# Hybrid decoder layer on eight cores: attention weights loaded once for two tiles of queries, second buffers for queries and gates, and output weights cast from memory to memory

**Trace summary.** One profiled execution on the slowest core, in us unless ns is written; L12 is line 12 of the kernel. 1 busy time (PEld: TensorE's weight loads), 2 busy tenths in 40 slices (PEclk: granted clock), 3 DMA queues, 4 the chain that ended last, 5 costly groups with the idle time before them and its releaser, 6 DMA issues.

```text
span 781.6 us, 14161 instructions; the slowest of 8 cores (763.7 to 781.6 us)
## 1 busy us (share of the span) xinstructions
PE 675.1 (86%) x4464; PEld 355.2 (45%) x4464; DVE 407.9 (52%) x966; ACT 357.8 (46%) x676; POOL 175.7 (22%) x217
## 2 busy tenths in 40 slices
PE   1699799989998998878965638998999999999895
PEld 0256455545554555444433314554444444444442
DVE  3205755798589768747163205753455422332356
ACT  0233446565657565832573404454534455545400
POOL 8001322246235514543163002100210000000000
PEclk9879999999999999999997959999999999999988
DMA  9994698279928991999989999525932240011131
GB/s 105 155 184 89 82 146 128 66 109 113 197 57 130 145 181 20 162 170 145 166 128 234 179 167 147 109 90 172 144 56 84 79 162 1 30 53 28 55 135 81
DMA packets 67719, 91.48 MB, mean 117 GB/s; under 512 B 6848, under 2 KB 58176, under 8 KB 66624
## 3 DMA queue, kind: packets, MB, share of 16 engines
q0 software_dynamic: 59008, 58.46, 53.3%
q1 hardware_dynamic: 8640, 32.12, 12.1%
HBM read 133.30 MB, written 14.68 MB: 189 GB/s over the span
## 4 chain that ended last, share of the span: by engine, by line
PE 66%; DMA 13%; DVE 9%; issue 5%; ACT 3%; POOL 3%; DVEq 0%; ACTq 0%; POOLq 0%; SPq 0%
PE ps L591 17%; PE ps L801 15%; DMA arena<-w_in 10%; PE ps L585 8%; PE ps L758 5%; PE ps L602 3%; DMA arena<-pos 3%; PE ps L724 3%; PE ps L722 3%; PE ps L677 1%; POOL arena L1322 1%; DVE arena L1066 1%; DVE arena L1065 1%; PE ps L689 1%; POOL arena L1361 1%
## 5 line engine op out<-in xcount | busy, mean ns | idle before, releaser
L591 PE MATMUL ps<-arena 128*128 128x512 bf16 x896 | 256.6, 399 | 35.7 <-DMA arena<-xT 16.2
L966 ACT ACTIVATE arena<-ps 128x512 bf16<-128x512 f32 (+1 forms) x176 | 100.3, 577 | 111.2 <-PE ps L724 53.7
L801 PE MATMUL ps<-arena 128*128 128x512 bf16 x512 | 129.2, 386 | 0.8 <-ACT arena L973 0.8
L591 PEld LDWEIGHTS ps<-arena 128*128 128x128 bf16 x896 | 82.5, 102 | 92.9 <-issue 51.9
L585 PE MATMUL ps<-arena 128*128 128x512 bf16 x384 | 94.6, 391 | 18.4 <-DMA arena<-w_in 17.7
L1322 POOL DMA_DIRECT2D arena<-w_in x43 | 38.8, 903 | 181.4 <-PE ps L591 119.7
L758 PE MATMUL ps<-arena 128*128 128x129 bf16 x672 | 67.8, 223 | 7.6 <-ACT arena L966 5.5
L801 PEld LDWEIGHTS ps<-arena 128*128 128x128 bf16 x512 | 46.1, 99 | 49.1 <-issue 9.6
L1361 POOL TENSOR_TENSOR arena<-arena 128x512 bf16<-128x512 f32 x32 | 40.6, 1268 | 117.3 <-DVE arena L1066 117.3
L758 PEld LDWEIGHTS ps<-arena 128*128 128x128 bf16 x672 | 46.6, 99 | 41.7 <-issue 22.7
L862 ACT ACTIVATE arena<-ps 128x512 bf16<-128x512 f32 x64 | 37.6, 595 | 61.0 <-PE ps L585 50.1
(11 more groups left out here) (150 smaller groups left out, 923.0 us busy)
## 6 DMA issues: line engine op xcount, KB each, us to landing
arena<-w_in POOLq DMA_DIRECT2D x39, 1024.0 KB, 12.8
arena<-x SPq DMA_DIRECT2D x16, 512.0 KB, 3.6
y<-arena SPq DMA_DIRECT2D x16, 512.0 KB, 2.6
arena<-xT POOLq DMA_DIRECT2D x7, 1024.0 KB, 18.8
catm_s<-arena SPq DMA_DIRECT2D x4, 1024.0 KB, 7.1
arena<-w_out POOLq DMA_DIRECT2D x4, 1024.0 KB, 30.4
arena<-catm_s SPq DMA_DIRECT2D x4, 1024.0 KB, 6.6
trig_s<-arena SPq DMA_DIRECT2D x4, 512.0 KB, 7.0
```

Source lines behind the costliest of these rows:

```text
L591: mm = pe.matmul(ps[b][:], WR[sl][:, kc, cs], X[xslot(kind, j)[1]][:, kc, :], start=kc == 0, stop=kc == 7)
L801: mm = pe.matmul(ps[b][:], src, WO[:, kc, half * 512:(half + 1) * 512], start=kc == 0, stop=kc == 15)
L966: act.activation(out=E[:, idx % 4, lo:hi], in_=ps[BANK["s", idx]][:, lo:hi], func=AF.Exp, scale=SC128).then_inc(*bank.freed(("s", idx)))
```

**Starting point.**

| | before |
|---|---|
| median of 3 runs | 783.39 us (780.62 to 839.26) |
| the profiled execution | 783.19 us, its slowest core (core 3) has a span of 781.6 us |
| spans of cores 0 to 7 | 768.2, 779.2, 763.7, 781.6, 763.9, 776.0, 777.6, 766.8 us |
| granted TensorE clock, cores 0 to 7 | 0.961, 0.952, 0.958, 0.944, 0.959, 0.954, 0.949, 0.957 |
| busy on core 3 | PE 86%, PEld 45%, DVE 52%, ACT 46%, POOL 22% |
| chain of waits that ended last | PE 66%, DMA 13%, DVE 9%, issue 5%, ACT 3%, POOL 3% |
| issues arena<-w_in (GpSimd queue), 1,024 KB | 39, median 12.8 us to landing |
| issues arena<-w_out (GpSimd queue), 1,024 KB | 4, median 30.4 us to landing |
| issues arena<-catm_s (SyncE queue), 1,024 KB | 4, median 6.6 us to landing |

**Reference program.**

```python
x_m, z_m, q_a, k_a, v_a, z_a, q_c, z_c = _split_cols(x @ w_in, IN_SPLITS)   # 1024,1024, then six of 512
...                                                   # mLSTM group: conv, gates, chunkwise state, norm
out_m = (h + mlstm_skip * x_conv) * jax.nn.silu(z_m)
qa, ka = _rotary(q_a, positions), _rotary(k_a, positions)     # 4 heads of 128
out_a = _moba_attention(qa, ka, v_a) * jax.nn.silu(z_a)       # causal, blocks of 256, own block + top 3 past
out_c = _memory_attention(q_c, mem, w_mem_kv) * jax.nn.silu(z_c)   # 256 memory tokens, 4 heads of 128
mixed = jnp.concatenate([out_m, out_a, out_c], axis=-1) @ w_out    # 2048 x 1024
y = _layer_norm(DEEPNORM_ALPHA * x + mixed, ln_g, ln_b)
```

**Modification.** It has four parts. Each load of a query or gate weight serves two tiles: q and qc for tiles 0 and 1 are projected in stage j = 3, those of tile 2 in tile 1, those of tile 3 ahead of tile 2; za and zc for tiles 0 and 2 ahead of those tiles, for tiles 1 and 3 while tiles 0 and 2 run. QC and the gates Z get more buffers, partly in weight and x slots. The output weights are cast from memory to memory in eight pieces, issued on the GpSimd queue in stages j = 1 and 2, and read back in bfloat16 by one 4 MB transfer of the SyncE queue in tile 0. The waits and the places of the other loads follow.

```diff
...
     wl += [("km", 0, 0), ("vm", 0, 0), ("q", 0, 0), ("qc", 0, 0)]
-    for T in range(4):
-        wl += [("za", 0, T), ("zc", 0, T)] + ([("q", 0, T + 1), ("qc", 0, T + 1)] if T < 3 else [])
+    wl += [("za", 0, 0), ("zc", 0, 0), ("q", 0, 1), ("qc", 0, 1), ("za", 0, 1), ("zc", 0, 1)]
+    slot = [g % 3 for g in range(len(wl) - 4)] + [1, 2, 0, 1]
 
     last = {"xm": 8, "zm": 8, "vm": 2}
+    twice = ("q", "qc", "za", "zc")
 
...
         ev = [(n, ("pj", kind, c, j, s)) for s in range(4)]
-        if c % 4 == min(4, last.get(kind, 4)) - 1:
-            g = wl.index((kind, c // 4, j))
-            if g + 3 < len(wl):
-                ev.append((0, ("ldw", g + 3)))
+        if c % 4 == min(4, last.get(kind, 4)) - 1 and (kind not in twice or j % 2):
+            g = wl.index((kind, c // 4, j // 2 if kind in twice else j))
+            later = [k for k in range(g + 1, len(wl)) if slot[k] == slot[g]]
+            if later and wl[later[0]] != ("za", 0, 1):
+                ev.append((0, ("ldw", later[0])))
         return ev
...
                 fill.append((0, ("trv", j + 1, c // 2)))
+            if j in (1, 2) and c % 2 == 0:
+                fill.append((0, ("castwo", 4 * j - 4 + c // 2)))
         fill.append((0, ("ldx", j + 2)))
...
         else:
-            fill += tiles("km", 0) + tiles("vm", 0) + tiles("q", 0) + tiles("qc", 0)
+            fill += tiles("km", 0) + tiles("vm", 0) + tiles("q", 0) + [(0, ("trl", 1))] + tiles("qc", 0) + tiles("q", 1) + [(0, ("trl", 2))] + tiles("qc", 1)
         plan += weave(main, fill)
...
     for T in range(4):
-        plan += [e for _, e in tiles("za", T) + tiles("zc", T)] + [("ldx", 4 + T + 2)] * (T < 2)
+        if T == 0:
+            plan += [e for _, e in tiles("za", 0) + tiles("zc", 0)] + [("ldx", 6)]
+        elif T == 2:
+            plan += [("ldw", wl.index(("za", 0, 1)))] + [e for _, e in tiles("q", 3) + tiles("qc", 3) + tiles("za", 2) + tiles("zc", 2)]
         end = idx + sum(1 for it in items if it[1] == T)
...
         fill = []
-        if T < 3:
-            fill += [(0, ("trl", T + 1))] + tiles("q", T + 1)
+        if T == 0:
+            fill += tiles("za", 1) + tiles("zc", 1) + [(0, ("ldx", 7))]
+        elif T == 1:
+            fill += tiles("q", 2) + [(0, ("trl", 3))]
+        elif T == 2:
+            fill += tiles("za", 3) + tiles("zc", 3) + [(0, ("ldcat", 2))]
         else:
...
                 o += osl(i)
-            o += [(0, ("ln2", 4 * T - 1))] + ([(0, ("ldcat", T))] if T < 3 else [])
+            o += [(0, ("ln2", 4 * T - 1))] + ([(0, ("ldcat", T))] if T == 1 else [])
             if sel:
...
             fill += o
-        if T < 3:
-            fill += tiles("qc", T + 1)
+        if T == 1:
+            fill += tiles("qc", 2)
         plan += weave(main, fill)
...
         QA = [view(100704, [P, 4, 512]), view(92464, [P, 4, 512])]
-        QC = view(104800, [P, 4, 512])
+        QC = [view(104800, [P, 4, 512]), view(96560, [P, 4, 512])]
         WO = view(108896, [P, 16, 1024])
         XROW = [view(141664, [P, DM], F32), view(145760, [P, DM], F32), view(0, [P, DM], F32), view(4096, [P, DM], F32)]
-        LNG, LNB = view(96560, [P, DM], F32), view(149856, [P, DM], F32)
+        LNG, LNB = view(191104, [P, DM], F32), view(149856, [P, DM], F32)
         GSB = view(158128, [P, 16, 8], F32)
...
         E = view(176560, [P, 4, 512])
-        Z = view(180656, [P, 2, 4 * 512]).rearrange("p g (c d) -> p g c d", c=4)
+        Z = [view(o_, [P, 2, 4 * 512]).rearrange("p g (c d) -> p g c d", c=4) for o_ in (180656, 33024, 180656, 57600)]
         ON = view(188976, [P, 2, 512])
         RD = view(191024, [P, 2, 4], F32)
-        CATA = [view(197168, [P, 8, 512])] * 3 + [view(73984, [P, 8, 512])]
+        CATA = [view(o_, [P, 8, 512]) for o_ in (197168, 197168, 65792, 73984)]
         SELT = [view(84224, [8, 4, 512]), view(154032, [8, 4, 512])]
...
         def wslot(kind, c, j):
-            g = WL.index((kind, c // 4, j))
-            return g, g % 3
+            g = WL.index((kind, c // 4, j // 2 if kind in ("q", "qc", "za", "zc") else j))
+            return g, SLOT[g]
 
...
                         acquire(b, ("O", i, half))
-                        w.wait_ge(*d_wo[3])
-                        w.wait_ge(*d_catl[T // 3][T])
+                        w.wait_ge(*d_wo["w"])
+                        w.wait_ge(*d_catl[T][T])
                         w.wait_ge(*bank.is_free(("ot", 8 * T + 7)))
...
                         else:
-                            dst = Z[:, int(kind == "zc"), c, :]
+                            dst = Z[j][:, int(kind == "zc"), c, :]
                             if j == 0:
...
                                 w.wait_ge(*cbf[14, 3])
+                            elif j == 1:
+                                w.wait_ge(*bank.is_full(("qc", 3, 1)))
+                            elif j == 2:
+                                w.wait_ge(*bank.is_free(("o", 7, 1)))
                             else:
-                                w.wait_ge(*bank.is_free(("o", 8 * j - 1, 1)))
+                                w.wait_ge(*bank.is_full(("zc", 3, 2)))
                         act.activation(out=dst, in_=src[:], func=AF.Silu).then_inc(*bank.freed(key))
...
                         elif kind == "qc":
-                            dst, src_ = QC[:, c, :], src[:]
+                            dst, src_ = QC[j % 2][:, c, :], src[:]
                             if j == 0:
                                 w.wait_ge(*bank.is_free(("tr", 2, 3)))
+                            elif j == 1:
+                                w.wait_ge(*bank.is_full(("U", 15, 3)))
                             else:
-                                w.wait_ge(*bank.is_full(("s", LAST_M[j - 1])))
+                                w.wait_ge(*bank.is_full(("s", LAST_M[j - 2])))
                         elif kind == "km":
...
                     if g >= 3:
-                        k0, p0, j0 = WL[g - 3]
-                        w.wait_ge(*bank.is_full((k0, 1 if k0 == "vm" else 4 * p0 + 3, j0)))
+                        k0, p0, j0 = WL[max(k for k in range(g) if SLOT[k] == SLOT[g])]
+                        w.wait_ge(*bank.is_full((k0, 1 if k0 == "vm" else 4 * p0 + 3, 2 * j0 + 1 if k0 in ("q", "qc", "za", "zc") else j0)))
+                    if (kind, j) == ("za", 1):
+                        w.wait_ge(*bank.is_free(("o", 15, 1)))
                     if kind in ("km", "vm"):
...
                         src = w_in_v[:, :, W_COL[kind] + 512 * part:W_COL[kind] + 512 * part + 512]
-                    load(d_w[g % 3], (g,), WR[g % 3][:], src)
+                    load(d_w[SLOT[g]], (g,), WR[SLOT[g]][:], src)
 
...
                         pool.memset(VM[:, :, :, 128:130], 1.0).then_inc(*pads.inc("vm"))
-                    elif kind == "ldwo":
-                        w.wait_ge(*d_cats[3])
-                        w.wait_ge(*hn[3, 3, 3])
-                        w.wait_ge(*bank.is_free(("tr", 3, 3)))
-                        for q4 in range(4):
-                            load(d_wo, (q4,), WO[:, 4 * q4:4 * q4 + 4, :], w_out_v[:, 4 * q4:4 * q4 + 4, :])
+                    elif kind == "castwo":
+                        load(d_wos, a, wob_d[:, 2 * a[0]:2 * a[0] + 2, :], w_out_v[:, 2 * a[0]:2 * a[0] + 2, :])
 
...
                         w.wait_ge(*hn[3, 3, 3])
-                    elif T < 3:
-                        w.wait_ge(*bank.is_full(("O", 4 * T - 1, 1)))
+                    elif T == 1:
+                        w.wait_ge(*bank.is_full(("O", 3, 1)))
+                    elif T == 2:
+                        w.wait_ge(*bank.is_full(("zc", 3, 3)))
                     else:
                         w.wait_ge(*rot["q", 3, 3])
-                    sp.dma_start(out=CATA[T], in_=catm_d[T]).then_inc(*d_catl[T // 3].inc(T))
+                    sp.dma_start(out=CATA[T], in_=catm_d[T]).then_inc(*d_catl[T].inc(T))
 
...
                     kind, a = ev[0], ev[1:]
-                    if kind == "tra":
+                    if kind == "ldwo":
+                        w.wait_ge(*d_cats[3])
+                        w.wait_ge(*hn[3, 3, 3])
+                        w.wait_ge(*bank.is_free(("tr", 3, 3)))
+                        w.wait_ge(*d_wos[7])
+                        sp.dma_start(out=WO, in_=wob_d).then_inc(*d_wo.inc("w"))
+                    elif kind == "tra":
                         spill_trig(*a)
...
```

More of the change, by code:

```diff
@@ L297, in make_plan @@
     plan.append(("ln2", 15))
-    return plan, wl, items, heads
+    return plan, wl, slot, items, heads
 def build_nc(counts):
@@ L329, in build_nc @@
     trig_d = nc.dram_tensor("trig_s", [4, P, 1024], F32, kind="Internal").ap()
+    wob_d = nc.dram_tensor("wob_s", [P, 16, 1024], BF16, kind="Internal").ap()
     w_in_v = w_in_d.rearrange("(kc p) n -> p kc n", p=P)
@@ L335, in build_nc @@
     memT_v = memT_d.rearrange("(kc p) t -> p kc t", p=P)
-    PLAN, WL, ITEMS, HEADS = make_plan()
+    PLAN, WL, SLOT, ITEMS, HEADS = make_plan()
```

(7 more changed lines are left out.)

**After the run.** Slower: a run takes 5.4% more time than it did.

| | before | after |
|---|---|---|
| median of 4 runs | 782.0 us (779.74 to 839.26) | 823.3 us (820.38 to 825.54) |
| ratio to before | 1 | 1.0536, 95% interval 1.0478 to 1.0594 |
| profiled execution | 783.19 us, span 781.6 us | 825.54 us, span 824.0 us (core 5) |
| spans of the cores | 763.7 to 781.6 us | 798.2 to 824.0 us |

The kernel is 5.4% slower.

A forecast was written before the change was run, and what follows sets the result against it. TensorE was taken to set the time where the change acts, except at the border of query tiles 0 and 1. The sum was 783.4 - 30.5 + 11 = 764 us, taken as 762 us, with a range from 747 to 779 us.

The forecast's parts named there:

- The removed waits: At the border of query tiles 0 and 1: 17.4 + 2.9 + 7.2 = 27.5 us of TensorE time won.
- The 3 us that it added for matmuls behind the shorter wait: At the border of query tiles 0 and 1: about 3 us more won on matmuls slowed behind the shorter wait.
- The price of the casts: Stages 1 and 2: 4.2 MB of casts, 15 us of all transfer engines per stage, counted as 8 us of new waits.
- its other side: Casts delay every weight load of stages 1 and 2, 15 us each; late gate weights cost 8 us; 38 us lost, 791 us.
- the number of matmuls stays: Whole kernel: the change leaves the matmul count as it was; no time was added for it.
- The border has no weights to wait for: Border of tiles 0 and 1: tile 1's gates are projected inside tile 0, so the 17.42 us gate weight wait goes.
- the 4 MB read back: Output weights read back without a cast: 12 us at 0.34 MB per us, expected to be there when tile 1 begins.
- The late gate weights ahead of the third tile: Ahead of tile 2: two gate weights loaded late, under 14 us of query projections, counted as 3 us of waits.

**Why the prediction was wrong.**

The main cause: the casts of the output weights from memory to memory, put into the two mLSTM stages. Taken out of the changed kernel they give back 24.6 us of the 42.7 us (823.3 to 798.7 us); added alone to the kernel before they cost 28.8 us (782.65 to 811.43 us). The forecast was 762 us, faster; it came out at 823.3 us.

- **The removed waits.** The prediction took 27.5 us out of the border between the first two tiles of queries (a 17.42 us wait for a gate weight, 7.18 us behind GpSimd, 2.85 us of slow matmuls). In the first tile alone this is right: with casts and table changes away it took 39.3 us where before, less the query work that moved, is 66.3 us, 27.0 us less. The 3 us that it added for matmuls behind the shorter wait did not show in that.
- **The price of the casts** was sized rightly in transfer time and wrongly as a wait. 15 us of all transfer engines per stage was forecast; in stage 1 the casting queue was busy 72.3% of 75 us before and 78.9% of 91 us after, 17.6 us more, for 2.1 MB. But only 8 us of waits in all were counted for it, beside transfers that are busy 0.77 and 0.79 of the time. This is the failed step: the idle share was no room for the casts. Most of the idle time lay in one piece at the end of each stage (engines busy 0.01 from 220 to 230 us in stage 1), when every slot (one of the three buffers for weights) is full and the next load may not be issued: none was from 208.4 to 236.1 us. The casts were issued at the start, from 164 to 180 us, and took a median of 26.1 us to land. There the engines of before were already full or nearly so (shares of 1.04, 0.75, 1.07 and 1.12 in the four stretches from 170 to 210 us). With the casts among them the weight loads of stage 1 took a median of 23.2 us to land in place of 12.7 us, and as each load is issued only when a slot comes free, a late load makes the next one late. The stages grew by 13.4 and 12.7 us. The prediction had this as its other side, at 30 us for the two stages. Moving the casts to the end of the stage, where the transfers had stood idle, brought back 11.0 us (812.3 us), since they just fill that time and run over into the next stage.
- **The gates** were not priced at all. The prediction said that the number of matmuls stays and looked at TensorE only. Projecting gates while scores run alternates Silu and Exp on ScalarE: 28 more table loads of 1.283 us. With Exp in place of Silu for these gates the first tile falls from 50.9 to 38.9 us and the third from 96.8 to 87.8 us. The Trainium skill, "ScalarE: Activation LUTs", section "Table sets: the hidden batching unit", asks for activations to be batched by set; the trace agrees on what mixing does. Yet the end time moved only by 6.4 us with the casts in (823.3 to 816.9 us, little more than the spread of the measurement) and by 11.9 us without them (798.7 to 786.8 us).
- **The border has no weights to wait for**, said the prediction. It has: the query weights of the third tile, whose load is issued in the middle of the first, when their slot comes free. They came 7.9 us late, and 18.0 us late once the first tile ran without table loads, which is where that gain went. The load meets the 4 MB read back, issued at nearly the same moment. The prediction priced that at 12 us and held it harmless because it would itself be there in time; it landed after 23.0 us, with the layer norm rows, two rows of x and 1 MB of mLSTM output in the same queue. Cut to 512 KB, it took the wait from 18.0 to 6.5 us and the kernel from 786.8 to 774.0 us. In the kernel before the gate weights came 17.4 us late beside the output weights; the change made the output weights collide with another load.
- **The late gate weights ahead of the third tile** were forecast at 3 us and waited for 4.3 us; the 32 matmuls behind them took 8.75 us in place of 7.07 us.

The three costs, taken away one after the other, are 24.6, 11.9 and 12.7 us, in all 49.3 us, the way from 823.3 to 774.0 us. That last kernel is 8.6 us under its own kernel before, but it leaves out the output weights and the Silu of half the gates: it shows what the costs are, and no complete kernel here was faster than before. Even there more than half of what the change wins in its first tile is lost in its second: 109.2 us where the moved work asks for 95.0 us. Of these 14.2 us, 6.5 and 4.1 us are the two waits for weights and 2.4 us the slower matmuls behind the second wait (9.5 us in place of 7.07 us, at a granted clock of 0.74). The rest, and the 6 us by which the fourth stage with the added queries runs over without casts (96.3 us for 90.3 us), were not taken apart.

**What to carry to other kernels.**

Idle time of the transfer engines is worth something only if the work to be put there can be issued in it: look at the share in stretches of a few microseconds, not of a stage, and at what frees the slots. When a transfer is taken off one wait, look up which load is issued next to it in the new order, and price it by the bytes that run beside it. And when projections move among attention scores, count ScalarE's functions in their new order, not its passes.

**What the runs showed of the hardware.**

- A change of table on ScalarE cost 1.28 us and next to nothing more: a Silu ended at 464.22 us, the load began at 464.23 us and the next Exp at 465.53 us. The Trainium skill, "ScalarE: Activation LUTs", section "What ACT_TABLE_LOAD costs", gives about 1.28 us for the load, which agrees, and a further 1.38 us of drain, 2.66 us in all; no gap of that size is in this trace (the 17 loads ahead of an Exp had 0.3 us of idle time before them in all), and the measurement decides.
- Two queues in flight did not share evenly by bytes. From 430 to 470 us, in the kernel without casts and with Exp gates, transfers without a cast moved 8.39 MB in 1,392 packets and took 65.4% of the engines' time, the casting ones 1.76 MB in 1,734 packets and 32.3%. The Trainium skill, "DMA: Bandwidth & Descriptors", section "Queues, rings and completion order", says that an engine goes round the queues packet by packet; packet counts that are far nearer to each other than the bytes, with packets of 6.0 KB against 1.0 KB, fit it, but no record here shows the turns.
- A cast from memory to memory was no cheaper than a cast load into the chip: 2.1 MB for 17.6 us more of the engines in stage 1 (72.3% of 75 us on core 3 of before, 78.9% of 91 us on core 5 of after), 0.12 MB per us, against 0.14 MB per us for all casting transfers of the kernel before.
